# Hybrid decoder step: attention in 19 two-group steps, two steps ahead

**Profiler page.** One profiled execution on the slowest core, in us unless ns is written; L12 is line 12 of the kernel. 1 busy time (PEld: TensorE's weight loads), 2 busy tenths in 40 slices (PEclk: granted clock), 3 DMA queues, 4 the chain that ended last, 5 costly groups with the idle time before them and its releaser, 6 DMA issues. The chain is left out here.

```text
span 2110.8 us, 30900 instructions
## 1 busy us (share of the span) xinstructions
PE 1914.6 (91%) x12534; PEld 1778.2 (84%) x12534; DVE 993.7 (47%) x1676; ACT 592.1 (28%) x893; POOL 281.7 (13%) x336
## 2 busy tenths in 40 slices
PE   3989799979878999999998999877877899999997
PEld 3989666769767899999998998666667899999996
DVE  3489823354224543434344111388983543434342
ACT  3234522231214322222223222343332321212121
POOL 0145100004201000000011000255430100000001
PEclk9999855578779999999999999987787999999998
DMA  5112300010003122222222222201102122222221
GB/s 167 51 60 71 122 0 1 1 41 2 1 1 112 64 80 80 79 79 79 79 79 70 80 79 71 69 21 41 41 31 70 60 81 80 79 79 81 79 83 51
DMA packets 35876, 131.75 MB, mean 62 GB/s; under 512 B 4176, under 2 KB 6432, under 8 KB 35280
## 3 DMA queue, kind: packets, MB, share of 16 engines
q1 hardware_dynamic: 34272, 121.78, 17.5%
q0 software_dynamic: 1088, 6.25, 0.8%
q10 hardware_dynamic: 432, 2.56, 0.5%
HBM read 119.73 MB, written 10.84 MB: 62 GB/s over the span
## 5 line engine op out<-in xcount | busy, mean ns | idle before, releaser
L363 PE MATMUL ps<-x_hi,wsp 128*128 128x296 f32 x4096 | 745.7, 303 | 30.7 <-DVE x_lo L331 28.3
L363 PEld LDWEIGHTS ps<-x_hi,wsp 128*128 128x128 f32 x4096 | 621.9, 191 | 41.1 <-issue 21.7
L345 ACT ACTIVATE wsp<-ring 128x1024 fp32r<-128x1024 f32 x200 | 211.9, 1061 | 908.4 <-PE ps L363 877.8
L363 PE MATMUL ps<-x_lo,wsp 128*128 128x296 f32 x2048 | 449.2, 301 | 0.0
L363 PE MATMUL ps<-hid,wsp 128*128 128x296 f32 x3072 | 420.7, 299 | 0.0
L363 PEld LDWEIGHTS ps<-hid,wsp 128*128 128x128 f32 x3072 | 419.8, 188 | 0.0
L349 DVE TENSOR_TENSOR wsp<-ring,wsp 128x1024 fp32r<-128x1024 f32 x200 | 249.1, 1247 | 217.9 <-ACT wsp L345 217.3
L363 PEld LDWEIGHTS ps<-x_lo,wsp 128*128 128x128 f32 x2048 | 337.6, 191 | 0.0
L417 DVE TENSOR_TENSOR h<-h,ps 128x592 f32<-128x592 f32 x80 | 61.7, 772 | 327.1 <-PE ps L363 327.1
L462 DVE TENSOR_SCALAR sq<-ps 128x592 f32<-128x592 f32 x64 | 49.6, 775 | 204.1 <-PE ps L363 204.1
L279 POOL TENSOR_TENSOR rn<-sq 128x592 f32<-128x592 f32 x4 | 7.6, 1910 | 877.8 <-ACT sq L270 877.8
(11 more groups left out here) (299 smaller groups left out, 2119.5 us busy)
## 6 DMA issues: line engine op xcount, KB each, us to landing
ring<-in_w SPq DMA_DIRECT2D x200, 512.0 KB, 3.3
arena<-in_shgrn SPq DMA_DIRECT2D x8, 512.0 KB, 3.7
out_hgrn_s<-arena SPq DMA_DIRECT2D x8, 512.0 KB, 2.6
arena<-in_kvpages SPq DMA_DIRECT2D x16, 192.0 KB, 2.5
h<-in_x SPq DMA_DIRECT2D x4, 592.0 KB, 18.6
out_y<-xn SPq DMA_DIRECT2D x1, 2368.0 KB, 7.1
arena<-in_sdelta POOLq DMA_DIRECT2D x1, 2048.0 KB, 8.9
out_delta_s<-arena POOLq DMA_DIRECT2D x1, 2048.0 KB, 8.2
```

Of the source, the lines that this page charges most:

```text
L345: nc.scalar.activation(wsp[:, j % 2, 0, :], ring[:, j % SLOTS, :], ACT.Copy).then_inc(w_hi, 1)
L363: mm = nc.tensor.matmul(ps[:, 2 * (j % 2) + e, 0:HALF], a[:, k * P:(k + 1) * P], b[:, k, e * HALF:(e + 1) * HALF], start=(k == 0 and a is ...
```

**Old kernel.**

| | before |
|---|---|
| measured time, median of 3 | 2107.56 us |
| profiled execution, its own time | 2112.62 us |
| span of the profiled execution | 2110.8 us |
| PE busy, DVE busy, ACT busy, POOL busy | 1914.6, 993.7, 592.1, 281.7 us |
| attention stage | about 255 to 436 us |
| granted PE clock, 255 to 285 / 285 to 436 us | 0.53 / 0.50 |
| PE, DVE and ACT busy, 362 to 408 us | 46.0, 14.7, 11.2 us |
| PE busy in 254 to 438 us: value matmuls (L1234) | 57.6 us |
| PE busy: prompt logits (L1186, L1189) | 53.2 us |
| PE busy: transposes of probabilities (L1221) | 42.3 us |
| PE busy: sample index scores (L1059, L1061) | 30.0 us |
| longest waits there: ACT exp L1369 for the DVE maximum | 77.7 us in 30 waits |

**Computes.**

```python
rel = jax.nn.relu(jnp.einsum('bqhd,bsd->bqhs', qi.astype(jnp.float32), ikf))
score = jnp.einsum('bqh,bqhs->bqs', wi.astype(jnp.float32) * idx_scale, rel)
score = jnp.where(is_meta, META_BONUS, score)
...
_, sel = lax.top_k(score, k_sel)
...
logits = jnp.einsum('bqgrd,bqkgd->bqgrk', qg, kg) * att_scale
logits = jnp.where(valid[:, :, None, None, :], logits, -jnp.inf)
p = jax.nn.softmax(logits, axis=-1)
o = jnp.einsum('bqgrk,bqkgd->bqgrd', p, vg)
```

**Change tried.** Attention becomes 19 steps: 16 of one prompt tile and one pair of heads (one of each group, on opposite partition halves), 2 of the samples (4 samples, both groups), 1 of the meta queries. The two heads' matmuls are issued in alternation, and the logits two steps ahead. The 64 sample keys are left out of the prompt steps (528 keys in the widest, not 592). The probabilities are divided by their sums before they are transposed, and the values are the stationary operand, the transposed probabilities the moving one, so that the output arrives feature-major: the second transpose is gone, and the rows of `w_out` are ordered on the host to match. Three pairs of probability buffers take the place of two single ones. The sample index scores come in two calls of two heads, in banks 1 and 3, after steps 1 and 3 (before: four calls at items 10 to 13), and the sample selection starts after step 4.

The new and changed functions (of the old ones only short parts are shown here):

```diff
-        def pe_sample_scores(hd):
-            b = HD * (hd % 2)
-            if hd == 0:
+        def pe_sample_scores(half):
+            if half == 0:
                 nc.tensor.wait_ge(sg("pages_in"), 16 * NS * NPG)
                 nc.tensor.wait_ge(sg("sq_ready"), 3)
-                nc.tensor.wait_ge(sg("mix_a"), 1)
             else:
-                nc.tensor.wait_ge(sg("idx_rel"), IDX_HEADS * (NT - 1) + hd)
+                nc.tensor.wait_ge(sg("idx_rel"), IDX_HEADS * (NT - 1) + 2)
             for s in range(NS):
-                nc.tensor.matmul(ps[0:SAMP, 7, 0:PAST], iqpad[b:b + HD, hd // 2, s, :], pages[b:b + HD, s, :, 1, :],
-                                 start=(s == 0), stop=(s == NS - 1))
-            nc.tensor.matmul(ps[0:SAMP, 7, PAST:PAST + SAMP], proj[b:b + HD, IQ0 + hd // 2, 0:SAMP],
-                             proj[b:b + HD, IK0, 0:SAMP], start=True, stop=True).then_inc(sg("idx_mm"), 1)
+                for e in range(2):
+                    b = slice(HD * e, HD * (e + 1))
+                    nc.tensor.matmul(ps[0:SAMP, 1 + 2 * e, 0:PAST], iqpad[b, half, s, :], pages[b, s, :, 1, :],
+                                     start=(s == 0), stop=(s == NS - 1))
+            for e in range(2):
+                b = slice(HD * e, HD * (e + 1))
+                nc.tensor.matmul(ps[0:SAMP, 1 + 2 * e, PAST:PAST + SAMP], proj[b, IQ0 + half, 0:SAMP],
+                                 proj[b, IK0, 0:SAMP], start=True, stop=True).then_inc(sg("idx_mm"), 1)
...
-                nc.vector.memset(out_[:, 0:SAMP], NEG)
...
-            nc.tensor.wait_ge(sg("mix_a"), NT - 2)
-            if a:
-                nc.tensor.wait_ge(sg("expanded"), 1)
-            nc.tensor.matmul(ps[:, 7, 0:PAST + HEAD], C("expand")[0:SAMP, P * a:P * (a + 1)], sbias[0:SAMP, :],
-                             start=True, stop=True).then_inc(sg("ex_mm"), 1)
+            nc.tensor.matmul(ps[:, 1 + 2 * a, 0:PAST + HEAD], C("expand")[0:SAMP, P * a:P * (a + 1)],
+                             sbias[0:SAMP, :], start=True, stop=True).then_inc(sg("ex_mm"), 1)
...
+        PAIRS = len([(t, j) for t in range(1, NT) for j in range(A_HEADS // 2)])
+        WORK = [("p", t, j) for t in range(1, NT) for j in range(A_HEADS // 2)] + [("s", a) for a in range(2)] + [("m",)]
+        N_MIX = len(WORK)
+        def plm(m, e):
+            if m % 3 == 2:
+                return rn if e else sq[:, 1, :]
+            return ct2[:, e, :] if m % 3 == 0 else region(B + 7680, 2, META + SEQ)[:, e, :]
+        ppT = [xflat[:, 4 * T + 1024 * e:4 * T + 1024 * (e + 1)].rearrange("p (h c) -> p h c", h=2) for e in range(2)]
+        pmT = [sq[:, 0, 256 * e:256 * (e + 1)].rearrange("p (h c) -> p h c", h=2) for e in range(2)]
+        def keys(m):
+            it = WORK[m]
+            return {"p": META + P * it[1] if it[0] == "p" else 0, "s": PAST + HEAD, "m": HEAD}[it[0]]
+        def rows(m):
+            return 4 * META if WORK[m][0] == "m" else P
+        def kind_logits(m, e):
+            W = keys(m)
+            return ps[0:rows(m), 2 * e, 0:W] if W <= 512 else ps[:, 2 * e:2 * e + 2, 0:W // 2]
+        def hidden(m):
+            it = WORK[m]
             if it[0] == "p":
+                return bias[it[1]][:, SAMP:SAMP + keys(m)]
+            return ebias[:, it[1], :] if it[0] == "s" else C("metab")[0:rows(m), :]
+        def pe_att_logits(m):
+            it = WORK[m]
+            W = keys(m)
+            if m:
+                nc.tensor.wait_ge(sg("aq_max"), m)
+            half = slice(0, HD), slice(HD, P)
             if it[0] == "p":
+                _, t, j = it
+                if W > 512:
+                    nc.tensor.wait_ge(sg("idx_rel"), IDX_HEADS * NT)
+                w_ = W if W <= 512 else W // 2
+                for c in range(W // w_):
+                    for e, r in enumerate(half):
+                        mm = nc.tensor.matmul(ps[:, 2 * e + c, 0:w_], proj[r, AQ0 + j, COL0[t]:COL0[t] + P],
+                                              proj[r, AK0, SAMP + w_ * c:SAMP + w_ * (c + 1)], start=True, stop=True)
+                a = it[1]
+                    for e, r in enumerate(half):
+                        nc.tensor.matmul(ps[32 * s:32 * (s + 1), 2 * e, 0:PAST],
+                                         qs[r, 4 * a + s].rearrange("p h q -> p (h q)"), pages[r, 4 * a + s, :, 0, :],
+                                         start=True, stop=True)
+                for e, r in enumerate(half):
+                    mm = nc.tensor.matmul(ps[:, 2 * e, PAST:PAST + HEAD],
+                                          qs[r, 4 * a:4 * a + 4].rearrange("p s h q -> p (s h q)"),
+                                          proj[r, AK0, 0:HEAD], start=True, stop=True)
+                for e, r in enumerate(half):
+                    mm = nc.tensor.matmul(ps[0:4 * META, 2 * e, 0:HEAD], qm[r].rearrange("p h q -> p (h q)"),
+                                          proj[r, AK0, 0:HEAD], start=True, stop=True)
+            mm.then_inc(sg("aq_mm"), 1)
+        def dve_att_max(m, link):
+            R, W = rows(m), keys(m)
+            nc.vector.wait_ge(sg("aq_mm"), m + 1)
+            if m >= 3:
+                nc.vector.wait_ge(sg("aq_tr"), m - 2)
+            top = mx[0:R, 2 * (m % 2):2 * (m % 2) + 2]
+            for e in range(2):
+                link(nc.vector.tensor_tensor_reduce(
+                    out=folded(plm(m, e)[0:R, 0:W]), in0=kind_logits(m, e), in1=folded(hidden(m)),
+                    scale=1.0, scalar=NEG, op0=ALU.add, op1=ALU.max, accum_out=top[:, e:e + 1]))
+            link(nc.vector.tensor_scalar(top, top, -HD ** -0.5, None, ALU.mult), "aq_max")
+        def act_att_exp(m):
+            R = rows(m)
+            nc.scalar.wait_ge(sg("aq_max"), m + 1)
+            if m >= 2:
+                nc.scalar.wait_ge(sg("aq_n"), m - 1)
+            for e in range(2):
+                p = plm(m, e)[0:R, 0:keys(m)]
+                ins = nc.scalar.activation(p, p, ACT.Exp, scale=HD ** -0.5,
+                                           bias=mx[0:R, 2 * (m % 2) + e:2 * (m % 2) + e + 1],
+                                           accum_out=rsum[0:R, m % 2, e:e + 1])
+            ins.then_inc(sg("aq_exp"), 1)
+        def dve_att_scale(m, link):
+            R = rows(m)
+            rs = rsum[0:R, m % 2, 0:2]
+            nc.vector.wait_ge(sg("aq_exp"), m + 1)
+            link(nc.vector.reciprocal(rs, rs))
+            for e in range(2):
+                p = plm(m, e)[0:R, 0:keys(m)]
+                ins = nc.vector.tensor_scalar(p, p, rs[:, e:e + 1], None, ALU.mult)
+            ins.then_inc(sg("aq_n"), 1)
+        def whole_tiles(m):
+            it = WORK[m]
+            return {"p": it[1] if it[0] == "p" else 0, "s": NPG, "m": 0}[it[0]]
+        def pe_att_turn(m):
+            it, R = WORK[m], rows(m)
+            first = META if it[0] == "p" else 0
+            rest = 0 if it[0] == "p" else P * whole_tiles(m)
+            nc.tensor.wait_ge(sg("aq_n"), m + 1)
+            if m:
+                nc.tensor.wait_ge(sg("aq_eva"), m)
+                nc.tensor.wait_ge(sg("aq_evd"), m)
+            for u in range(whole_tiles(m)):
+                for e in range(2):
+                    nc.tensor.transpose(ps[:, 4 + e, P * u:P * (u + 1)],
+                                        plm(m, e)[:, first + P * u:first + P * (u + 1)], C("ident"))
+            for e in range(2):
+                mm = nc.tensor.transpose(ps[0:HEAD, 6, P * e:P * e + R], plm(m, e)[0:R, rest:rest + HEAD],
+                                         C("ident")[0:R, 0:R])
+            mm.then_inc(sg("aq_tr"), 1)
+        def act_att_turned(m):
+            n = whole_tiles(m)
+            nc.scalar.wait_ge(sg("aq_tr"), m + 1)
+            if m >= 2:
+                nc.scalar.wait_ge(sg("aq_o"), m - 1)
+            if n == 0:
+                nc.scalar.sem_inc(sg("aq_eva"), 1)
+                return
+            for e in range(2):
+                ins = nc.scalar.activation(ppT[m % 2][:, e, 0:P * n], ps[:, 4 + e, 0:P * n], ACT.Copy)
+            ins.then_inc(sg("aq_eva"), 1)
+        def dve_att_head(m):
+            nc.vector.wait_ge(sg("aq_tr"), m + 1)
+            if m >= 2:
+                nc.vector.wait_ge(sg("aq_o"), m - 1)
+            R = rows(m)
+            turned = ps[0:HEAD, 6, 0:2 * P].rearrange("p (h c) -> p h c", h=2)
+            if WORK[m][0] == "p":
+                ins = nc.vector.tensor_copy(pmT[m % 2][SAMP:HEAD], turned[0:META])
+            else:
+                ins = nc.vector.tensor_copy(pmT[m % 2][0:HEAD, :, 0:R], turned[:, :, 0:R])
+            ins.then_inc(sg("aq_evd"), 1)
+        def pe_att_values(m):
+            it, R = WORK[m], rows(m)
+            nc.tensor.wait_ge(sg("aq_eva"), m + 1)
+            nc.tensor.wait_ge(sg("aq_evd"), m + 1)
+            if m:
+                nc.tensor.wait_ge(sg("mix_a"), m)
+            half = slice(0, HD), slice(HD, P)
             if it[0] == "p":
+                for u in range(it[1]):
```

(205 more changed lines are left out.)

48 lines of the change are left out of this document (removed).

**Estimate beforehand.** TensorE was taken to bound the attention stage: some -75 us of its work, plus 25 to 30 us of waits, gave -48 us and 2060 us for the kernel, range 2032 to 2088 us.

**After the run.** Faster: a run takes 4.4% less time than it did.

The changed kernel takes 2011.91 us (median of 4 runs, 2011.51 to 2013.43) against 2099.86 us of the kernel before (median of 4): a ratio of 0.9563, 95% interval 0.9528 to 0.9598. The kernel before spreads from 2092.11 to 2114.02 us over the 31 executions that were timed beside other kernels, so the size of the gain in us is known to some 10 us only, while the changed kernel repeats to 2 us.

The account below looks back on a forecast made before the run.

Parts of the forecast that it names:

- 100 to 105 us of TensorE work: Attention stage: TensorE work left after some -75 us from paired scores, logits and values and the dropped second transpose.
- 25 to 30 us of waits: Attention stage: TensorE waits added for VectorE's extra scalings and chain in early steps, and its idling during sample scores.
- sum of -48: Whole kernel: net forecast change in us, with the attention stage falling from 181 to about 130 us.
- Overlap of two heads: Attention matmuls on opposite array halves run together: scores -15 us, prompt logits -28 us, values -26 us.
- 26 us for the values: Attention value matmuls: a pair costs at most about a transpose's 0.30 us, so 57.6 us become about 32.
- The strongest way to the other side: Attention: float32 matmuls don't overlap, values gain nothing, steps lengthen; stage +15 us, 2123 us; slower by over 1%: chance 0.04.

**Why the prediction was right in direction and too small by almost half.**

**The main cause of the measured outcome is TensorE's granted clock in the attention stage.** The forecast had no change of it. It was 0.50 (1.2 of 2.4 GHz) from 285 to 436 us before; in the changed kernel it is 0.77 over the first 30 us of the stage, then 1.00 over 31 us, 0.75 over 9 and 0.90 over 12. The number that shows it: the kernel before, with its 37 old attention items and only the matmuls of the sample index scores alternated so that two heads overlap, took 2032.5 us; with the same two calls, banks and matmuls, head after head, it took 2103.7 us and kept 0.50 from 260 us to the end of the stage. So 71 us can be had without any of the new steps, by one loop order. Of these the scores' own saving is 16 (24.5 us for 64 instructions head after head, 8.4 overlapped and mostly at full clock); the other 55 are the same instructions at a faster clock, the value matmuls at 26.0 in place of 40.8 us among them.

**The step of the prediction that failed** is the clock that its sum left at 0.50; the runs showed 0.75 to 1.00 in its place. The prediction priced all of the new stage by rows taken at half clock and kept that clock for the sum: 100 to 105 us of TensorE work plus 25 to 30 us of waits, so 130 us for the stage (its sum of -48 stands for 133). The work itself was well sized. An estimate of it is TensorE's busy time times the granted clock: window by window in the changed kernel, 23.20 x 0.77 + 23.75 x 1.00 + 5.75 x 0.75 + 11.74 x 0.90 = 56.5 us of full clock, which is 113 us at half clock, 8 to 13 us more than forecast. Before, the same product is 28.08 x 0.53 + 147.67 x 0.50 = 88.7 us. The work fell to 0.64 of what it was; the stage fell from 181 to 82 us, to 0.45. By this estimate no forecast that leaves the clock at 0.50 can reach 82 us.

**How the gain divides depends on the order.** Taken first, in the old form, the clock is worth some 55 us and the scores 16, and the rest of the change adds 21. Taken last it is worth less: at 0.50 the new stage would take at least its 113 us of TensorE work, so the work alone could have brought at most 68 of the 99 us by which the stage fell, and the clock brought at least 31. These last two numbers are estimates, and no run holds the new form at 0.50.

**Overlap of two heads: right.** The prediction took two matmuls on opposite halves to run together, from a pair that started 0.01 us apart. With the heads of the steps apart 32 logits instructions take 9.2 us, in alternation 4.6 us, at the same length of one (409 and 408 ns); the 160 value instructions take 28.5 and 12.9 us. The section "Part 3: Packing small matmuls — row/col tiling" of the page "TensorE: Matmul & The Clock Gate" of the Trainium skill says that matmuls whose tiles of the array don't conflict run at the same time; the trace agrees. In time, with the heads' logits and values apart in the steps alone the kernel takes 2039.1 us, 27 us more than the changed one, and with only the scores apart 2025.8 us, 14 us more; with both 2062.3 us, 50 us more.

**The parts don't add up, because they share one effect.** On the kernel before, overlapped scores bring 71 us; in the changed kernel, taking that overlap away costs 14. In the new form the clock rises again once the scores are over (0.50 over 260 to 300 us, 0.95 over 300 to 340), in the old form it did not. Once the clock is up, all else that the change does is worth 2032.5 - 2011.9 = 21 us.

**The waits: right in kind, and too large.** The prediction said that VectorE would bound part of the new stage, with its added scalings, maxima and the selection, and gave 25 to 30 us for all waits. It is busy 29.14 of 31 us in the prompt steps after 285 us, and TensorE, at full clock, waits for it; in all TensorE is idle for 17.6 of the 82 us. With logits one step ahead the kernel takes 2010.2 us, so the second step brings nothing; that VectorE has no time left to use it fits this, but is argued. With the values in their old form (the probabilities stationary, 128 columns loaded for 64 that pass, without the second transpose) it takes 2021.6 us, 10 us more, though its value instructions take some 21 us more and the clock over 260 to 300 us is 0.69 in place of 0.88; the forecast had 26 us for the values.

**The strongest way to the other side** (no overlap, longer steps, 2123 us) did not come about. Even with all heads' matmuls apart the changed kernel is faster than the kernel before, 2062.3 us.

**What stays open.** Why the old items hold a clock of 1.0 once it is there but don't reach it from 0.50; why one of nine executions of the kernel before with overlapped scores lost it again (2074.9 us); and what lifts it in the changed kernel with all heads apart, where it rose from 0.50 over 308 to 312 us to 0.87 over 312 to 316 with TensorE busy throughout. The form of the values is a candidate there, and no run tests it. Nor was it tried how much overlap of the scores is enough. The 20 us by which the kernel before varies go with its mean granted clock too (0.897 to 0.901 for 2092 to 2098 us, 0.890 to 0.897 for 2104 to 2114), but no profile shows where.

**What to carry to other kernels.**

Read the granted clock of a stretch before pricing it, and make two sums, one at each level: a TensorE that is busy 147.67 of 151 us at 0.50 has room that no count of its work shows, here 71 us for one loop order. Where matmuls use a part of the array, alternate them between halves in issue order; it is a change of one loop, and can be tried alone before the stage around it is rewritten. After such a gain look for the new bound before adding depth: here VectorE was busy 29.14 of 31 us, and issuing further ahead brought nothing.

**What was not expected of the hardware.**

A TensorE that is hardly ever idle can stay at half clock. In the kernel before it is busy 147.67 of the 151 us from 285 to 436 us, at 0.50 throughout; in the changed kernel it is busy 23.75 of 31 us, at 1.00. The section "Why this matters for your kernels" of the Trainium skill's page "TensorE: Matmul & The Clock Gate" advises to keep TensorE busy without gaps to get its full clock; here the busy share alone does not tell the clock, and the measurement decides. In the kernel before with overlapped scores the rise came inside a run of 32 instructions of 64x256 that took 4.78 us (0.50 over the 2 us from 284 us, 0.81 over the next 2, then 1.00). In the other order 29 of the same took 10.99 us, with no rise.

The clock can also stay where it is: the same old items ran at 0.50 when they met it at 0.50, and at 1.00 from 300 to 360 us when they met it at 1.00.
